# Residual columns added by TensorE through the identity, and whole blocks from block 0

### What does this kernel compute?

```python
x = x + merged @ w_o[l]
h2 = rms_norm(x, norm2_g[l])
x = x + peer_layer(h2, peer_wq[l], peer_keys[l], peer_u[l], peer_v[l])
return rms_norm(x, norm_f_g)

# peer_layer, the last step: each token has 8 heads x 16 experts
# idx: their numbers out of 128*128, gate*hid: their weights
v = Vt[ib]                                       # (tokens, 8, 16, 2048)
return jnp.einsum('thk,thkd->td', gb * hid, v)
```

### Which lines change?

TensorE adds the residual's columns 704 to 2047 (`X`) into the PSUM sums by a product with the identity, before block 0 and partly before and between the scatter steps; the blocks then add onto them. The room of these columns in `X` then holds the third `v_raw` buffer and the second `v_lo` buffer, so that all blocks take the whole form. There are seven `starts` buffers, later fourteen. The scatter uses other PSUM banks; the copy of its last batch goes from ScalarE to VectorE, and the first high part is made before that copy is waited for. At the end ScalarE squares the sums where they lie in PSUM, and VectorE writes the scaled output to `y_dense`.

```diff
-CRING = 5
-WIDE_FROM = 14 * CRING
+CRING = 7
+STARTS_AHEAD = 4
+WIDE_FROM = 10 * CRING
-WHOLE_FROM = 32
...
-    if n < WHOLE_FROM:
-        return [(pair, 0), (pair, 1)] if n % 2 else []
-    return [(pair, 1 - n % 2)] if WHOLE_FROM < n and pair < BLOCKS // 2 else []
+    return [(pair, 1 - n % 2)] if 0 < n and pair < BLOCKS // 2 else []
...
-        v_raw = [at(f"v_raw{n}", kib, [DW]) for n, kib in enumerate((112, 117.25, 105))]
+        v_raw = [at(f"v_raw{n}", kib, [DW]) for n, kib in enumerate((112, 117.25, 2.75))]
-        v_lo = [at(f"v_lo{n}", kib, [DW], f32r) for n, kib in enumerate((160, 40))]
+        v_lo = [at(f"v_lo{n}", kib, [DW], f32r) for n, kib in enumerate((160, 10.75))]
+        y_dense = at("y_dense", 133.5, [NT, DW])
...
-        scatter_bank = [half[:, n, SC * P:2 * SC * P] for half in (scr, acc) for n in range(2)]
+        scatter_bank = [scr[:, 0, GW:2 * GW], scr[:, 1, GW:2 * GW], vbank, acc[:, 1, GW:2 * GW]]
...
+            sp.wait_ge(x_summed, 1)
+            load_v(2)
             sp.wait_ge(hot_used, 2 + BATCHES + 11)
             load_v(0)
             sp.wait_ge(hot_used, 2 + BATCHES + 14)
             load_v(1)
-            sp.wait_ge(scattered, 2 + NT * P // SC)
-            load_v(2)
...
+                if n < BATCHES - 1:
+                    scatter_out(1, n)
+            act.wait_ge(hot_used, 2 + 2 * BATCHES)
+            high_v(0)
             act.wait_ge(scattered, 2 + NT * P // SC)
...
             for t in range(NT):
-                act.wait_ge(y_summed, t + 1)
-                a.activation(junk, X[:, t, CW:D], ACT.Square, accum_out=stat[:, 5, NT + t:NT + t + 1]
+                act.wait_ge(v_used, 2 * BLOCKS - 1 + t)
+                a.activation(junk, y[t][:, 0:DW], ACT.Square, accum_out=stat[:, 5, NT + t:NT + t + 1]
                              ).then_inc(squared, 1)
...
+            dve.wait_ge(hot_used, 2 + 2 * BATCHES)
+            v.tensor_copy(weight_of1[:, :, P - SC:P].rearrange("p a s -> p s a"),
+                          scatter_bank[(BATCHES - 1) % 4].rearrange("p (s a) -> p s a", a=P)).then_inc(scattered, 1)
...
             for n in range(BLOCKS):
                 dve.wait_ge(v_hi_ready, n + 1)
-                if n < WHOLE_FROM:
-                    for c, cols in enumerate(VHALF):
...
-                        v.tensor_tensor(v_lo[0][:, cols], v_raw[n % RAWS][:, cols], v_hi[:, n % 2, cols].bitcast(fp32),
-                                        ALU.subtract).then_inc(v_ready, 1)
-                        add_start(2 * n + c)
...
+                if n >= 2:
+                    dve.wait_ge(v_used, 2 * (n - 2) + 2)
+                elif n == 1:
+                    dve.wait_ge(x_summed, NT)
+                v.tensor_tensor(v_lo[n % 2][:, :], v_raw[n % RAWS][:, :], v_hi[:, n % 2, :].bitcast(fp32),
+                                ALU.subtract).then_inc(v_ready, 2)
+                if n == 0:
+                    low_e(0, 0)
+                    low_e(0, 1)
+                add_start(2 * n)
+                for pair, t in weights_at(n):
+                    low_e(pair, t)
+                add_start(2 * n + 1)
...
-                v.tensor_tensor(X[:, t, CW:D], y[t][:, 0:DW], X[:, t, CW:D], ALU.add).then_inc(y_summed, 1)
+            dve.wait_ge(squared, 1 + 5 * NT + 1)
+            v.tensor_tensor(y_dense[:, 0, :], y[0][:, 0:DW], gain_f[:, CW:D], ALU.mult).then_inc(y_gained, 1)
...
+                v.tensor_scalar(part, part, stat[:, 3, 0:1], None, ALU.mult).then_inc(y_ready, 1)
...
+                v.scalar_tensor_tensor(out=y_dense[:, 1, cols], in0=y[1][:, cols], scalar=stat[:, 3, 1:2],
+                                       in1=gain_f[:, YHALF[n]], op0=ALU.mult, op1=ALU.mult).then_inc(y_ready, 1)
...
+            def take_residual(t, *pieces):
+                flat = (acc, scr)[t][:, :, :].rearrange("p a n -> p (a n)")
+                for at0, end in pieces:
+                    last = t_.matmul(flat[:, at0:end], ident[:, :], X[:, t, CW + at0:CW + end], start=True, stop=False,
+                                     skip_group_check=True)
+                return last
+            last_row = buffer_of(GATHERS - 1)
+            pe.wait_ge(row_used[last_row], uses_before(GATHERS, last_row))
+            take_residual(0, VBANKS[0], VBANKS[2])
             turn_gate(1)
+            take_residual(0, VBANKS[1]).then_inc(x_summed, 1)
             for n in range(BATCHES):
                 scatter(1, n)
-
+            take_residual(1, VBANKS[0])
             pe.wait_ge(scattered, 2 + NT * P // SC)
+            take_residual(1, VBANKS[1], VBANKS[2]).then_inc(x_summed, 1)
...
-                if n < WHOLE_FROM:
-                    for c in range(2):
-                        pe.wait_ge(v_ready, 2 * n + c + 1)
-                        for t in range(NT):
-                            last = add(t, VPIECES[c], v_lo[0])
-                        last.then_inc(v_used, 1)
-                else:
-                    pe.wait_ge(v_ready, 2 * n + 2)
-                    for t in range(NT):
-                        add(t, VBANKS, v_lo[n % 2]).then_inc(v_used, 1)
+                pe.wait_ge(v_ready, 2 * n + 2)
+                for t in range(NT):
+                    add(t, VBANKS, v_lo[n % 2]).then_inc(v_used, 1)
```

More of the change, by code:

```diff
@@ L54 @@
 DW = D - CW
-VHALF = (slice(0, 768), slice(768, DW))
 YHALF = (slice(CW, CW + DW // 2), slice(CW + DW // 2, D))
-VPIECES = (((0, 512), (512, 768)), ((768, 1024), (1024, DW)))
 VBANKS = ((0, 512), (512, 1024), (1024, DW))
@@ L284, in build @@
         y_first = at("y_first", 128, [NT, CW])
+        y_dense = at("y_dense", 133.5, [NT, DW])
         starts = [at(f"starts{n}", kib, [CW]) for n, kib in enumerate(
-            (122.5, 125.25, 194.5, 197.25, 165.25, 24, 26.75, 29.5, 32.25, 35))]
+            (122.5, 125.25, 194.5, 197.25, 165.25, 105, 107.75, 24, 26.75, 29.5, 32.25, 35, 37.75, 40.5))]
         ff_room = at("ff_room", 200, [2 * KB])
@@ L396, in build @@
         start_landed = [sem(f"start_landed{j}") for j in range(2 * CRING)]
-        x_added = sem("x_added")
+        x_added, x_summed = sem("x_added"), sem("x_summed")
         v_landed = [sem(f"v_landed{j}") for j in range(RAWS)]
@@ L401, in build @@
         first_gained, first_out = sem("first_gained"), sem("first_out")
-        y_summed, y_ready, out_done = sem("y_summed"), sem("y_ready"), sem("out_done")
+        y_gained, y_ready, out_done = sem("y_gained"), sem("y_ready"), sem("out_done")
         block = ctx.enter_context(nc.Block())
@@ L459, in _ @@
             for t in range(NT):
+                for n in range(2):
+                    cols = slice(n * DW // 2, (n + 1) * DW // 2)
+                    sp.wait_ge(y_ready, 2 * t + n + 1)
+                    sp.dma_start(out_d[:, t, YHALF[n]], y_dense[:, t, cols]).then_inc(out_done, 16)
                 sp.wait_ge(first_out, t + 1)
                 sp.dma_start(out_d[:, t, 0:CW], y_first[:, t, :]).then_inc(out_done, 16)
-                for n, cols in enumerate(YHALF):
-                    sp.wait_ge(y_ready, 2 * t + n + 1)
-                    sp.dma_start(out_d[:, t, cols], X[:, t, cols]).then_inc(out_done, 16)
             sp.wait_ge(out_done, 16 * 3 * NT)
@@ L574, in _ @@
                                    .rearrange("q l f -> q (l f)")).then_inc(gain_f_in, 16)
-                if s == CRING - 1:
+                if s == STARTS_AHEAD:
                     pool.wait_ge(scattered, 2 + NT * P // SC)
@@ L578, in _ @@
                 if s == WIDE_FROM + CRING:
-                    pool.wait_ge(e_ready, WHOLE_FROM)
+                    pool.wait_ge(e_ready, P // PIECES)
                 if used:
@@ L871, in _, with high_v @@
                     hot_first(1, n + 6)
-                scatter_out(1, n)
+                if n < BATCHES - 1:
+                    scatter_out(1, n)
+            def high_v(n):
+                act.wait_ge(v_landed[n % RAWS], 16 * (n // RAWS + 1))
+                if n >= 2:
+                    act.wait_ge(v_used, 2 * (n - 2) + 2)
+                a.activation(v_hi[:, n % 2, :], v_raw[n % RAWS][:, :], ACT.Copy).then_inc(v_hi_ready, 1)
+            act.wait_ge(hot_used, 2 + 2 * BATCHES)
+            high_v(0)
             act.wait_ge(scattered, 2 + NT * P // SC)
@@ L893, in _ @@
             for n in range(BLOCKS):
[L894 to L897, removed]
+                if n:
+                    high_v(n)
                 for pair, t in weights_at(n):
@@ L901, in _ @@
                     square_first(0)
+            act.wait_ge(squared, 1 + 4 * NT + 1)
+            a.activation(stat[:, 5, 8:9], stat[:, 5, 0:1], ACT.Sqrt)
             square_first(1)
-            act.wait_ge(squared, 1 + 4 * NT + NT)
-            a.activation(stat[:, 5, 8:8 + NT], stat[:, 5, 0:NT], ACT.Sqrt)
+            y = [acc[:, :, :].rearrange("p a n -> p (a n)"), scr[:, :, :].rearrange("p a n -> p (a n)")]
             junk = weight_of[1][0][:, :, :].rearrange("p a s -> p (a s)")[:, 0:DW]
             for t in range(NT):
```

(40 more changed lines are left out.)

### What did one profiled run look like?

The page is one execution under the profiler, slowest core; times in us unless marked ns, Lnnn a source line. Parts: engine busy times, 40 slices in busy tenths (PEclk is TensorE's granted clock), DMA queues, the critical chain, the costliest instruction groups (busy, mean ns, idle before and its releaser), DMA issues.

```text
span 2060.5 us, 22988 instructions
## 1 busy us (share of the span) xinstructions
PE 1435.3 (70%) x8113; PEld 1258.7 (61%) x8113; DVE 1611.1 (78%) x2027; ACT 868.7 (42%) x1131; POOL 984.9 (48%) x699
## 2 busy tenths in 40 slices
PE   6999999999999999910000002212358999999997
PEld 6987998877888789910000002111357888888886
DVE  5465765455745556789999999977988999999998
ACT  4353432344333444211112226677755434444444
POOL 1002320000000000178888888888887768868873
PEclk9999999999999999965555555555579999999998
DMA  6555434544555554699999999999936999999996
GB/s 207 184 184 184 163 125 142 171 146 162 173 195 185 199 188 164 248 389 407 421 420 413 418 401 419 422 421 414 421 152 240 366 355 394 393 401 376 391 390 239
DMA packets 151804, 601.83 MB, mean 292 GB/s; under 512 B 14720, under 2 KB 14736, under 8 KB 118288
## 3 DMA queue, kind: packets, MB, share of 16 engines
q0 software_dynamic: 58048, 364.41, 43.9%
q1 hardware_dynamic: 93648, 236.02, 33.0%
HBM read 598.29 MB, written 2.10 MB: 291 GB/s over the span
## 4 chain that ended last, share of the span: by engine, by line
PE 51%; issue 16%; DVE 14%; POOL 8%; DMA 8%; ACT 2%; DVEq 0%; POOLq 0%; SPq 0%; ACTq 0%
PE acc L1702 7%; PE acc L1704 7%; PE acc L1703 7%; POOL slots L538 6%; DVE slots L1454 5%; PE acc L1685 4%; PE acc L1688 4%; PE acc L1687 4%; PE acc L1995 3%; DMA v_raw<-in_v_dense 2%; PE acc L1996 2%; PE scr L1996 2%; PE scr L1995 2%; PE acc L1997 2%; PE scr L1997 2%
## 5 line engine op out<-in xcount | busy, mean ns | idle before, releaser
L935 DVE TENSOR_TENSOR w_lo<-raw,w_hi 128x2048 fp32r<-128x2048 f32 x136 | 314.7, 2314 | 283.0 <-ACT w_hi L599 282.0
L1454 DVE SCALAR_TENSOR_TENSOR slots<-slots,acc 128x2048 f32<-128x2048 f32 x188 | 424.7, 2285 | 42.5 <-DMA slots<-in_peer_u,expert 39.9
L599 ACT ACTIVATE w_hi<-raw 128x2048 fp32r<-128x2048 f32 x136 | 260.1, 1913 | 408.0 <-PE acc L1704 264.7
L583 POOL DMA_INDIRECT starts<-in_v_gather,expert x256 | 356.5, 1393 | 115.3 <-DVE X L1601 79.6
L538 POOL DMA_INDIRECT slots<-in_peer_u,expert x256 | 250.8, 980 | 245.1 <-DVE expert L1426 145.7
L546 POOL TENSOR_TENSOR slots<-slots,N 128x2048 f32<-128x2048 f32 x62 | 280.7, 4527 | 34.6 <-DMA slots<-in_peer_u,expert 34.5
L897 ACT ACTIVATE v_hi<-v_raw 128x1344 fp32r<-128x1344 f32 x128 | 170.3, 1331 | 271.2 <-PE scr L1997 147.7
L793 ACT ACTIVATE slots<-slots 128x2048 f32<-128x2048 f32 x62 | 118.4, 1910 | 338.9 <-POOL slots L546 338.9
L1601 DVE SCALAR_TENSOR_TENSOR X<-starts,weight,X 128x704 f32<-128x704 f32 x256 | 242.2, 946 | 7.2 <-DMA starts<-in_v_gather,expert 6.8
L1965 PE MATMUL scr<-hot_a,hot_b 128*128 128x128 f32 x384 | 84.6, 392 | 219.5 <-DVE hot_b L1499 157.2
L1702 PE MATMUL acc<-w_hi,hT_hi 128*128 128x512 f32 x576 | 227.5, 395 | 2.7 <-DVE w_lo L935 2.7
(11 more groups left out here) (291 smaller groups left out, 3213.6 us busy)
## 6 DMA issues: line engine op xcount, KB each, us to landing
raw<-in_w_in SPq DMA_DIRECT2D x88, 1024.0 KB, 5.1
v_raw<-in_v_dense SPq DMA_DIRECT2D x128, 672.0 KB
raw<-in_w_o SPq DMA_DIRECT2D x16, 1024.0 KB, 5.0
raw<-in_peer_wq SPq DMA_DIRECT2D x16, 1024.0 KB, 5.3
raw<-in_w_a_up SPq DMA_DIRECT2D x8, 1024.0 KB, 5.1
raw<-in_w_b_up SPq DMA_DIRECT2D x8, 1024.0 KB, 5.1
slots<-in_peer_u,expert POOLq DMA_INDIRECT x256, 8.9
starts<-in_v_gather,expert POOLq DMA_INDIRECT x256
```

The costliest lines, as they stand in the source:

```text
L583: pool.indirect_dma_start(starts[j][:, :], None, v_gather[:, :], bass.IndirectOffsetOnAxis(ap=expert[:, s // NSEL, s % NSEL:s % NSEL + 1], ...
L599: a.activation(w_hi[:, m % 2, :, :], raw[:, m % 2, :, :], ACT.Copy).then_inc(hi_ready, 1)
L935: v.tensor_tensor(w_lo[:, m % 2, :, :], raw[:, m % 2, :, :], w_hi[:, m % 2, :, :].bitcast(fp32), ALU.subtract).then_inc(lo_ready, 1)
L1454: v.scalar_tensor_tensor(out=slots[j][:, :], in0=slots[j][:, :], scalar=1.0, in1=row, op0=ALU.mult, op1=ALU.mult, accum_out=hid_sum[:, t, ...
```

### What were the times without the change?

| | |
|---|---|
| time, median of 3 | 2062.31 us |
| profiled execution, its own time | 2062.2 us |
| its span | 2060.5 us |
| TensorE busy | 1435.3 us, 70% |
| VectorE busy | 1611.1 us, 78% |
| ScalarE busy | 868.7 us, 42% |
| GpSimd busy | 984.9 us, 48% |
| bytes moved | 601.83 MB, mean 292 GB/s |
| mean granted TensorE clock | 0.839 of full speed |

### What was predicted before the run?

It took TensorE, VectorE and the transfers as all full in the later blocks. Early blocks, head and end sum to 10.5 to 15 us; 2062.3 less 13.3 is 2049.0 us, range 2044.0 to 2057.0.

### Did it help?

New time over old: 0.9937, so faster.

The changed kernel takes 2050.09 us, the median of 6 runs (2046.71 to 2056.76), against 2063.28 us of the kernel before on the same chips; the ratio is 0.9937, with a 95% interval of 0.9918 to 0.9955. That is some 13 us, and the forecast time was 2049.0.

The account below looks back on a forecast made before the run.

Parts of the forecast that it names:

- The early blocks: First 32 blocks of the block stage: whole form and two low-part buffers bring the later pace, gaining 8 to 11 us.
- the later pace: Blocks after the first 32, before the change: 3.68 us each against 4.04; at it the early ones would save 11.5 us.
- The forecast doubt: Early blocks: transfers must rise from 282 towards 382 GB/s from the first block on, so 8 to 11 of 11.5 us counted.
- The head: Before the first block: last 832 identity columns, about 1.8 us, run beside the weights' split; 0 to 1 us gained.
- The end: After the last matmul: sums into X go, saving 2 to 2.5 us, perhaps 0.5 us more in scaling the first half.
- The rival, that more rows in flight crowd out the block loads: Block stage: all blocks stay at the early pace, 35 us more, 3 back at the end, 2094 us; given little chance.

### Why was the prediction right in its sum, and where its reason failed?

The main cause of the 13 us is that the early blocks no longer wait for gathered rows: the change has seven row buffers where there were five (from 1579 to 1691 us VectorE waited for rows 5.9 us in ten waits before the change, 1.0 us in two after it). With all of the change but five row buffers the kernel took 1.0009 of the time before (0.9994 to 1.0024), with six 0.9953, with seven 0.9937. The whole form of the early blocks adds to it, but only with the buffers there, and the shorter end adds 2.9 us. In the two traces, from the last expert weights on, the change gains 11.2 us: 1.0 up to the first subtraction, 7.9 in the first 32 blocks and 2.9 behind the last block, with 0.6 lost in the blocks between.

- **The early blocks, 8 to 11 us forecast.** The size came out just under that, 7.9 us: the first 32 blocks went from 4.04 to 3.80 us each. The reason was wrong, and the size is luck in so far as the change also brings the two row buffers, which the sum does not count. The prediction said that the whole form and the two low-part buffers give the early blocks the later pace. The whole form with five row buffers went at 4.22 us a block, no better than the half form with five (4.04 before; 4.11 with both parts put back). In the trace of before a row landed 8.30 us after its gather, its buffer came round in 10.4 us, and two rows a block from five such buffers make 4.15 us a block. The trace of before shows it: landings of gathered rows are 35.7% of the chain of waits from 1579 to 1691 us, its largest part. The prediction took only the busy shares of the stretch and the change's own words.
- **What the whole form is worth.** With seven row buffers and the early blocks in halves the kernel took 0.9967, against 0.9937 whole: some 6 us, though the intervals touch. So the two parts need each other: with both put back the kernel took 0.9987; the row buffers without the form bring that to 0.9967, the form without the row buffers to 1.0009, both to 0.9937. In the half form the chain of waits moves to the three raw buffers, which are let go by the second subtraction, behind an addition, and land 8 us later. Where the price of the half form lies, the traces tell in part. From the last expert weights on, halves with one low-part buffer took 539.8 us and whole blocks 533.3. A second low-part buffer for the halves brought 536.2 (3.82 us a block instead of 3.94 from block 4 to block 32), though the whole time shows no difference (0.9965). With both subtractions first, VectorE's waits for the high part fell from 5.1 to 1.1 us, but its work rose from 3.60 to 3.79 us a block, because two additions stood back to back, and the pace stayed (3.83; 0.9958 of the time). The whole form has the raw buffer free early, an instruction less, and a piece of other work between its two additions; how much each is worth of the 2.9 us that are left stays open.
- **The pace that is left.** From block 4 to block 32 the changed kernel goes at 3.68 us a block. TensorE's 18 products take 3.64 us (2036.26 to 2039.90 in the trace after), and VectorE's work without waits 3.53 us, so the early blocks are now nearly at TensorE's own pace. The first four blocks still take 18.4 us (17.7 before). After the change VectorE waits there 3.4 us for gathered rows, 2.3 of them for the third row, which lands at 1574.1 us; the first gather starts only at 1563.6, when GpSimd has made the last scatter inputs. Before the change the chain of these blocks went through TensorE's first block and then a block load of 7.93 us. TensorE had stood idle for 4.1 us ahead of that block and ran it at a granted clock of 0.50 of full speed (1.2 GHz), from 1562.5 to 1568 us; with the identity products in that gap the changed kernel shows 1.00 (2.4 GHz) from 1560 to 1580 us.
- **The transfers.** The forecast doubt, that they must rise from 282 towards 382 GB/s, was met: 388 GB/s from 1640 to 1740 us. But the 282 GB/s and the share of 0.78 were means over a stretch that begins 21 us ahead of the first block. Within the early blocks they rose from 354 to 387 GB/s, and the share from 0.97 to 1.00 (rows below). They were not the limit of before; with five buffers there were too few rows asked for.
- **The head.** It was forecast to gain 0 to 1 us, with the last 832 columns of identity products (1.8 us) hidden. They took 1.66 us and end 0.7 us before the block could start, and from the last scatter batch to the first block it is 4.6 us against 5.25. But the scatter ahead of it takes 0.6 us more (41.9 to 42.0 us from the last weights to the last batch in the changed kernel and its six variants, 41.3 before; why was not shown), so TensorE's first block gains nothing. VectorE's first subtraction, from which the early blocks are counted, comes 1.0 us earlier, 44.5 us after the weights against 45.5: the first high part no longer waits until the last batch is copied.
- **The end.** Forecast 2.5 to 3 us, measured 2.9: from the last product to the end of the span 11.6 us against 14.5, because ScalarE squares the sums in PSUM 0.4 us after the last product starts, where 3.0 us passed before.
- **The rival, that more rows in flight crowd out the block loads.** It did not happen: block loads land in 7.5 us (median) with seven row buffers and in 7.3 us with five, and the later blocks keep their pace (3.69 us, 3.68 before). The rows in flight were what the kernel lacked.

The early blocks' stretches, the kernel before (1579 to 1691 us) and the changed one (1584 to 1688 us); length, busy us of PE, PEld, DVE, ACT, POOL, then clock, DMA share, GB/s:

```profile
1579.00:1691.00 112.00, 107.54 (x680) 97.19 (x678) 103.12 (x141) 45.91 (x57) 79.61 (x58) 1.00 0.97 354
```

```profile
1584.00:1688.00 104.00, 102.93 (x510) 88.26 (x509) 101.90 (x114) 45.76 (x56) 77.47 (x58) 1.00 1.00 387
```

Here are the issues of the changed kernel from 1575 to 1690 us (count, KB each, median us to landing):

```profile
v_raw<-in_v_dense SPq DMA_DIRECT2D x31, 672.0 KB, 7.5
starts<-in_v_gather,expert POOLq DMA_INDIRECT x65, 7.6
```

The Trainium skill, page "DMA: Bandwidth & Descriptors", section "Anatomy of one DMA — SWDGE (gpsimd) path", gives a single transfer as 2.0 us plus its bytes at 436 GB/s; for a gather of 128 x 704 fp32 values, 352 KB, an estimate by it is 2.8 us. Here, with the DMA share at 1.00, it took 7.6 us, and the measurement decides: by 2.8 us, and the 2.1 us that the round of 10.4 us holds beside its landing, five buffers would have done for 2 x 4.9 / 5 = 2.0 us a block.

### What carries over to other kernels?

Count a ring of buffers by the round that the trace shows under load: time from issue to landing, plus issue and use, times uses per step, divided by the buffers. If that comes out at the pace of the stage (here 2 x 10.4 us / 5 = 4.15 us, against 4.04 measured), test the ring first, even where the consumer's own waits for it are short and few (here 6.5 us in 11 waits over the early blocks). One more buffer of that kind is a cheap test: the sixth gave most of the gain, the seventh little. Before crediting a faster form of the work, look at which wait the chain goes through in that stretch; lifting one ring may only bring forward the next, and two parts of a change may be worth something only together.

### What was not expected of the hardware?

- With the transfers full, a 352 KB gather and a 672 KB load take about the same time to land, 7.6 and 7.5 us.
- Two additions on VectorE directly behind each other, the second waiting for the first, take 2.00 us, 0.95 each and a gap; with a subtraction behind each, the next instruction starts 0.87 us after the addition. The same half blocks took 3.79 us in the one order and 3.60 in the other.
- The time of the whole kernel varies by some 10 us between runs (2046.71 to 2056.76 in six). Much of that arises ahead of the changed part: in the traces of the changed kernel and its six variants, whose code is the same up to there, the last expert weights came between 1515.5 and 1524.7 us. So a change of this size is read by ratios and by lengths of stretches.
